# Products with 64 stationary columns dealt in turn to the two halves of a PSUM bank's rows, in a hybrid attention and RWKV layer

## The chip, the cores and the metric

The kernel runs on one Trainium2 chip, on all 8 NeuronCores at once. The cores don't wait for each other: each computes its own 128 of the 1024 prompt positions and one of the 8 sampled sequences, and for that repeats the recurrent part over the whole prompt. The metric is the device time of the slowest core in microseconds (us). Everything is float32, or float32 split by hand into a high and a low part.

## The reference

One decoder layer: a combined projection, dilated window attention in three groups of four heads, RWKV-7 time mixing with eight heads of 64, gates, and a feed-forward layer with a short convolution. What the change touches computes these parts of it:

```python
# attention, per group; the three groups are merged by softmax of their log denominators
scores = jnp.where(mask, einsum('..qhd,..khd->..hqk', q, k) * dh ** -0.5, -inf)
o = einsum('..hqk,..khd->..qhd', exp(scores - lse), v)
# RWKV-7: per head a 64 x 64 state, token by token
def step(S, inp):
    r_t, w_t, k_t, v_t, na_t, nb_t = inp
    sa = einsum('bhij,bhj->bhi', S, na_t)
    S = S * w_t[:, :, None, :] + sa[..., None] * nb_t[:, :, None, :] + v_t[..., None] * k_t[:, :, None, :]
    return S, einsum('bhij,bhj->bhi', S, r_t)
```

## The kernel before

The recurrence is cut into NT = 8 chunks of 128 tokens. The eight heads lie in NC4 = 4 pairs: in tiles of 128 partitions, head 2c has rows 0 to 63 and head 2c+1 rows 64 to 127. `f` is the pair of these slices, `f = slice(0, 64), slice(64, 128)`. Eight PSUM banks are used: `bank[0..3]` for projections and attention, `bank[4..7]` in rotation for "units", one unit being one bank's worth of small products; `unit(x)` waits until the unit four places earlier has been read out.

The order of the work on each engine is a list written out by hand, `STEPS`: every engine walks it and does its part of each step. No planner reorders it. The steps that matter here:

- For each head pair c = 0 to 3: `tr` turns the prepared rates (L1956), `pa` and `pb` form the masked triangular products of four chunks each. In both, `masked_products` (L1964) gives nk and nt, VectorE masks them to strictly upper triangles (L1457 into `nkt`, L1464 into `nts`; key rows, query columns), and `applied` (L1974, unit "wv") multiplies `nkt` with the values `vtm`. In `pa` kv (L1986) comes before it; in `pb` qq (L1999). ScalarE copies wv's result to `rst` (L1073) and stores it. `nts` goes to memory by way of ScalarE's queue and comes back as `blk`, from which VectorE and GpSimd invert triangles (`inv`, L648, L652) during the key projections. Between `pa` and `pb` of one pair stand the spreading products (L1933) of the next pair; behind `pb` lora (L1913) and projections (L1870).
- For each chunk i: `cross` (L2163), `jt` (L2175), `jx` (L2184), `c64` (L2193), `j64` (L2202) assemble the inverse, `Z` (L2213) applies it, `GC` (`maps`, L2224 and L2225) gives the chunk's map of the state, `chain` (L2236) applies that map to the state. VectorE turns GC's result into `gi`, a 128 x 128 tile per pair with one 64 x 64 block for each of its two heads and zeros beside them (L1699), and adds to the state (L1716).
- Only for the last two chunks: `E` (`readouts`, L2249) and `Y` (`outputs`, L2258, L2262, L2263), which give this core's outputs.
- For each of the four attention head slots h: `sc` (scores, L2103 to L2107, banks 0 to 3), masking, maximum, exponential and division on VectorE and ScalarE, `pt` (transposes, L2116), `pv` (`head_out`: L2124 on TensorE into bank 3, L1620 on VectorE into `oT`). Their steps are interleaved with those of chunks 3 to 6. Behind `pv` come `jt` and `jx` of a later chunk and then the next head's `sc`, which waits for `a_out`, the event of L1620. After the last head `ao` (L2274) multiplies `oT` with the output weights.
- The single queries (a core's two halo positions and its sampled token) have their own attention, products with 12 stationary columns (L2046 to L2082).

The feed-forward part (L2338, L2348) and its weights' transfers come last. A matmul of float32 operands stands in the trace as two weight loads and two matmul records, one pair for each of two passes.

Of the kernel before, what the change touches and what calls it, by code (L numbers as in the profile page):

```python
# [21 lines left out]
ALU = mybir.AluOpType  # L22
# [4 lines left out]
P = 128  # L27
# [9 lines left out]
OWNC = slice(2, 2 + OWN)  # L37
SAMPLE = 2 + OWN
HD = 64
G, H = 3, 4  # L40
AW = G * H * HD
RH = 8
NC4 = RH // 2
# [9 lines left out]
NT = S // P  # L53
BL = 32
# [13 lines left out]
TILES = [(2, t) for t in range(8)] + [(1, t) for t in range(3, 8)] + [(0, t) for t in (6, 7)]  # L68
# [270 lines left out]
class Map:  # L339
# [24 lines left out]
    "zeroed_vector": ("tt_zeroed", "ti_zeroed", "xx_zeroed", "gi_zeroed", "sbd_zeroed", "yv_zeroed", "rd2_zeroed"),  # L364
    "gathered_pool": ("ktail", "gained", "uo_ready"),
    "single_vector": ("s_masked", "s_max", "s_pt", "s_rden", "om12", "oT_single", "qs"),
    "head_vector": ("a_masked", "a_max", "a_ptd", "a_rden", "a_normed", "a_out"),
    "head_scalar": ("s_exp", "a_exp", "a_pt"),
    "head_tensor": ("s_score", "s_turned", "s_att", "a_score", "a_turned", "a_att"),
    "sample_vector": ("smp_in", "smp_a", "smp_b", "smp_c", "smp_done", "y_sample", "y_pad"),  # L370
# [11 lines left out]
class Tally:  # L382
# [15 lines left out]
    def mark(self, name, key=0, by=1):  # L398
        stage = SEM_OF.get(name, name)
        self.raised[stage] = self.raised.get(stage, 0) + by  # L400
        self.events[name, key] = self.raised[stage]
        return self.sem(name), by
# [4 lines left out]
    def at(self, name, key=0):  # L407
        if self.known is None:
            return self.sem(name), 1
        return self.sem(name), self.known[name, key]  # L410
# [11 lines left out]
def build(nc, ins, outs, tally, ctx):  # L422
    mark, loaded, at = tally.mark, tally.loaded, tally.at
    f = slice(0, HD), slice(HD, P)
# [26 lines left out]
    vtm67 = m.put("vtm67", [P, NC4, 2, P])  # L451
# [30 lines left out]
    vtm = mb.put("vtm", [P, NT, P])  # L482
# [3 lines left out]
    nkt = mb.put("nkt", [P, 2, 4, P])  # L486
# [13 lines left out]
    vv = mb.put("vv", [P, len(TILES), H * HD])  # L500
# [14 lines left out]
    bb = mb.put("bb", [P, 2, NC4, P])  # L515
    gi = mb.put("gi", [P, NC4, P])
# [6 lines left out]
    def place(n, t):  # L523

        return cols[n][:, :, t * P:(t + 1) * P]
# [3 lines left out]
    zz, xx = place(0, 2), place(1, 2)  # L529
# [4 lines left out]
    pt = place(0, 6), place(0, 7)  # L534
# [7 lines left out]
    oT = mb.put("oT", [P, 2, W])  # L542
# [5 lines left out]
    sm = mb.put("sm", [P, 2, NC4, HD])  # L548
# [23 lines left out]
    bank = [ctx.enter_context(nc.psum_tensor(f"bank{i}", [P, 512], F32)) for i in range(8)]  # L572
# [711 lines left out]
    def _(dve):  # L1284
        TT = nc.vector.tensor_tensor
        STT = nc.vector.scalar_tensor_tensor
        TS = nc.vector.tensor_scalar
        CP = nc.vector.tensor_copy
# [328 lines left out]

        def head_out(h):
            dve.wait_ge(*at("a_att", h))
            CP(oT[f[h % 2], h // 2, OWNC], bank[3][f[h % 2], 0:P]).then_inc(*mark("a_out", h))  # L1620

        def sample(n):

# [188 lines left out]
        def ffn():  # L1812
# [13 lines left out]
            for m_, ns in enumerate(BANKS_Y):  # L1826
# [10 lines left out]
             "attend": attend, "prepare": prepare,  # L1837
             "ssc": single_scores, "spt": single_turned, "spv": single_out, "som": single_merged,
             "sc": scores, "pt": head_turned, "pv": head_out, "normal": normalised, "smp": sample,
             "cross": cross, "jt": joined, "jx": joined_turned, "c64": cross64, "j64": join64, "GC": maps,  # L1840
             "chain": chain, "E": readouts, "Y": outputs, "ao": attended, "mean": mean, "var": var, "merge": merge, "wo": wo,
# [4 lines left out]
    def _(pe):  # L1846
        MM = pe.matmul
# [3 lines left out]
        def unit(x):  # L1851
            n = UNIT_AT[x]
            if n >= 4:
                pe.wait_ge(*at(*unit_freed(UNITS[n - 4])))
            return bank[4 + n % 4]
# [113 lines left out]
        def applied(c, jj):  # L1969
            out = unit(("wv", c, jj))  # L1970
            pe.wait_ge(*at("unit_out_dve", ("nk", c, jj, 1)))
            for j in range(4):
                for hh in range(2):
                    last = MM(out[:, (2 * j + hh) * HD:(2 * j + hh + 1) * HD], nkt[:, hh, j],  # L1974
                              vtm[:, 4 * jj + j, f[hh]], start=True, stop=True)
            last.then_inc(*mark("unit", ("wv", c, jj)))

        def products_a(c):
            masked_products("nk", c, ktc, 0)
            masked_products("nt", c, sga, 0)  # L1980
            out = unit(("kv", c))
            pe.wait_ge(*at("unit_out_act", ("tr", c, 6)))
            pe.wait_ge(*at("unit_out_dve", ("tr", c, 7)))
            for i in range(NT):
                for hh in range(2):
                    last = MM(out[f[hh], i * HD:(i + 1) * HD], ktm[:, i, f[hh]], vtm[:, i, f[hh]], start=True, stop=True)  # L1986
            last.then_inc(*mark("unit", ("kv", c)))
            applied(c, 0)

        def products_b(c):  # L1990
            masked_products("nk", c, ktc, 1)
            masked_products("nt", c, sga, 1)
            pe.wait_ge(*at("rt", c))
            outs_ = [unit(("qq", c, hh)) for hh in range(2)]
            for i, cols_, at_ in ((NT - 1, OWNC, (0, P)), (NT - 2, slice(0, 2), (2 * P, 2 * P + 2))):
                w = cols_.stop - cols_.start
                for a, t in enumerate((sga, ktc)):
                    for hh in range(2):
                        last = MM(outs_[hh][:, at_[a]:at_[a] + w], t[f[hh], chunk(i)], rt[f[hh], c, cols_],  # L1999
                                  start=True, stop=True)  # L2000
                        if i == NT - 2 and a == 1:
                            last.then_inc(*mark("unit", ("qq", c, hh)))
            applied(c, 1)
# [115 lines left out]
        def head_out(h):  # L2119
            pe.wait_ge(*at("a_masked", (h, 3)))  # L2120
            for n in range(4):
                pe.wait_ge(*at("a_ptd" if n % 2 else "a_pt", (h, n)))
            for n in range(len(TILES)):
                last = MM(bank[3][f[h % 2], 0:P], vv[:, n, h * HD:(h + 1) * HD], pt[n // 8][:, n % 8], start=(n == 0),  # L2124
                          stop=(n == len(TILES) - 1))
            last.then_inc(*mark("a_att", h))

        def sample(n):
# [87 lines left out]
        def maps(i):  # L2216
            x = ("GC", i)
            out = unit(x)
            pe.wait_ge(*at("unit_out_act", ("Z", i, 1)))
            pe.wait_ge(*at(f"bb_loaded{i % 2}", i))  # L2220
            for h in range(RH):
                c, hh = h // 2, h % 2
                b = bb[:, i % 2, c, f[hh]]
                MM(out[f[hh], c * HD:(c + 1) * HD], zz[:, h, 0:HD], b, start=True, stop=True)  # L2224
                last = MM(out[f[hh], (NC4 + c) * HD:(NC4 + c + 1) * HD], b, zz[:, h, HD:P], start=True, stop=True)  # L2225
            last.then_inc(*mark("unit", x))

        def chain(i):
            if i == 0:
                return  # L2230
            x = ("chain", i)
            out = unit(x)
            pe.wait_ge(*at("gi", (i, 1)))
            pe.wait_ge(*at("state", i - 1))
            for c in range(NC4):
                last = MM(out[:, c * HD:(c + 1) * HD], gi[:, c], sm[:, i % 2, c], start=True, stop=True)  # L2236
            last.then_inc(*mark("unit", x))

        def query_parts(i):
            return (lambda c, hh, a: qb[:, c, hh, a]) if i == NT - 1 else (lambda c, hh, a: qbh[:, c, hh, a])  # L2240
# [11 lines left out]
        def outputs(i):  # L2252
            x, w, q = ("Y", i), (P if i == NT - 1 else 2), query_parts(i)
            out = unit(x)
            pe.wait_ge(*at("unit_out_dve", ("E", i)))
            pe.wait_ge(*at("sbd", (i - 1, 1)))
            for c in range(NC4):
                MM(out[:, c * w:(c + 1) * w], sbd[:, c], ee[:, c, 0:w], start=(c == 0), stop=False, skip_group_check=True)  # L2258
            for h in range(RH):
                c, hh = h // 2, h % 2  # L2260
                dst = out[f[hh], c * w:(c + 1) * w]
                MM(dst, zz[:, h, HD:P], q(c, hh, 0), start=False, stop=False, skip_group_check=True)  # L2262
                last = MM(dst, vtm67[:, c, i - (NT - 2), f[hh]], q(c, hh, 1), start=False, stop=(h == RH - 1),  # L2263
                          skip_group_check=True)
            last.then_inc(*mark("unit", x))

        def attended(n):
# [59 lines left out]
        def ffn():  # L2327
            for j in range(KF + LAG):
# [31 lines left out]
             "q": lambda j: own(("q", j)), "kn": key_norm,  # L2360
             "V": values, "ssc": single_scores, "spt": single_turned, "spv": single_out, "som": single_merged,
             "sc": scores, "pt": head_turned, "pv": head_out, "smp": sample, "ga": gate,
             "cross": cross, "jt": joined, "jx": joined_turned, "c64": cross64, "j64": join64, "Z": solved, "GC": maps,
             "chain": chain, "E": readouts, "Y": outputs, "ao": attended, "mean": mean, "var": var, "merge": merge, "wo": wo, "norm2": norm2, "ffn": ffn})


# [114 lines left out]
```

## Time and profile before

| | us |
|---|---|
| three runs, median (lowest to highest) | 681.74 (681.4 to 718.31) |
| the profiled execution | 681.53 |
| its span on the slowest core (core 0) | 679.7 |
| spans of the other cores | 669.6 to 677.8 |

The page gives busy time by engine, the busy share in 40 slices of the span, the chain of work that ended last, and the costliest groups of instructions; all of it for core 0. PE is TensorE, DVE is VectorE, ACT is ScalarE, POOL is GpSimd. "Idle before" is what an engine waited ahead of an instruction, with the instruction that released it. The granted clock of TensorE was 0.985 of full speed over core 0's span, 0.987 to 0.995 on the others.

### The profile page before, as it was taken

The page shows a single profiled execution, that of the slowest core. Times are in us where ns is not written, and L with a number is a line of the kernel's source. Part 1 is how long each engine was busy: PE and PEld are TensorE (multiplying, and loading weights), DVE is VectorE, ACT ScalarE, POOL GpSimd, SP SyncE. Part 2 cuts the span into 40 slices and gives each one's busy share as a digit, 9 for nine tenths or more (in the row PEclk, how much of TensorE's full clock was granted, in tenths as well). Part 3 has the DMA queues.
Part 4 walks back from the last instruction along what each step waited for, and adds up shares of the span by engine and source line. Part 5 has one row for each costly group of instructions (what it writes and reads, how often), then busy time and mean ns, then how long its engine had stood idle before and what let it go on. Part 6 is the DMA issues. An engine that isn't in the chain of part 4 may idle for free.

```text
span 679.7 us, 14422 instructions; the slowest of 8 cores (669.6 to 679.7 us)
## 1 busy us (share of the span) xinstructions
PE 644.0 (95%) x5971; PEld 588.9 (87%) x5971; DVE 366.8 (54%) x694; ACT 239.2 (35%) x538; POOL 104.8 (15%) x167
## 2 busy tenths in 40 slices
PE   4889999999998999989999999999999899999998
PEld 2689998989988999789989785888799899999997
DVE  0891845653656657899523562667636343333332
ACT  4645544436436222311221130433232043333332
POOL 0002220300302515396420000000000000000000
PEclk9999989999999999999999999799999999999999
DMA  8800264165043255040996953423123878788886
GB/s 255 258 31 3 92 162 131 42 172 162 32 142 97 71 155 160 32 154 13 279 249 177 232 160 113 122 71 105 46 94 108 290 226 276 257 290 279 274 288 212
DMA packets 79547, 107.27 MB, mean 158 GB/s; under 512 B 28759, under 2 KB 58906, under 8 KB 79418
## 3 DMA queue, kind: packets, MB, share of 16 engines
q1 hardware_dynamic: 60644, 94.78, 46.0%
q10 hardware_dynamic: 18838, 11.57, 5.5%
q8 instruction: 48, 0.79, 0.5%
q14 instruction: 17, 0.14, 0.1%
HBM read 92.03 MB, written 17.71 MB: 161 GB/s over the span
## 4 chain that ended last, share of the span: by engine, by line
PE 71%; DVE 12%; DMA 10%; issue 3%; ACT 2%; SPq 1%; POOL 1%; DVEq 0%; POOLq 0%; ACTq 0%
PE bank L1870 14%; PE bank L2338 10%; PE bank L2025 7%; PE bank L2348 5%; DMA wraw<-in_wst 4%; PE bank L2150 3%; PE bank L2213 3%; DVE krt L1484 3%; PE bank L2124 2%; PE bank L1956 2%; PE bank L1974 2%; PE bank L1964 2%; DMA xraw<-in_xp 2%; DMA cols<-in_st 2%; PE bank L1885 1%
## 5 line engine op out<-in xcount | busy, mean ns | idle before, releaser
L1870 PE MATMUL bank<-xhi,whi 128*128 128x342 f32 (+2 forms) x312 | 102.7, 329 | 6.5 <-DVE xlo L1314 3.5
L1870 PE MATMUL bank<-xhi,wlo 128*128 128x342 f32 (+2 forms) x312 | 99.7, 320 | 0.0
L1870 PE MATMUL bank<-xlo,whi 128*128 128x342 f32 (+2 forms) x312 | 99.5, 319 | 0.0
L2338 PE MATMUL bank<-xn,wraw 128*128 128x132 f32 x672 | 79.6, 277 | 1.2 <-DMA wraw<-in_wst 1.1
L2338 PEld LDWEIGHTS bank<-xn,wraw 128*128 128x128 f32 x672 | 77.2, 190 | 2.1 <-DMA wraw<-in_wst 2.0
L1870 PEld LDWEIGHTS bank<-xhi,whi 128*128 128x128 f32 x312 | 59.7, 191 | 12.7 <-issue 5.9
L1870 PEld LDWEIGHTS bank<-xlo,whi 128*128 128x128 f32 x312 | 59.6, 191 | 0.4
L1870 PEld LDWEIGHTS bank<-xhi,wlo 128*128 128x128 f32 x312 | 59.4, 190 | 0.0
L933 POOL COPY uo<-ug 128x5 f32<-128x5 f32 x44 | 8.3, 189 | 312.4 <-ACT ug L1264 312.4
L1818 DVE SCALAR_TENSOR_TENSOR cv<-ug,par,cv 128x131 f32<-128x131 f32 x44 | 15.6, 355 | 70.7 <-ACT cv L1268 70.5
L875 POOL TENSOR_TENSOR wlo<-wraw,whi 128x1024 fp32r<-128x1024 f32 x17 | 42.6, 2513 | 65.3 <-ACT whi L1152 64.4
L2348 PE MATMUL bank<-hh__149,wraw 128*128 128x131 f32 x352 | 43.3, 276 | 1.8 <-issue 1.6
L2348 PEld LDWEIGHTS bank<-hh__149,wraw 128*128 128x128 f32 x352 | 41.0, 189 | 3.0 <-issue 3.0
L1484 DVE RECIPROCAL krt<-krt 128x342 f32<-128x342 f32 (+3 forms) x18 | 31.7, 1759 | 14.6 <-ACT krt L1172 14.6
L1262 ACT ACTIVATE ug<-bank 128x130 f32<-128x130 f32 x44 | 12.2, 278 | 72.2 <-PE bank L2338 68.9
L2025 PE MATMUL bank<-whi,xhi 128*128 128x256 f32 x120 | 35.0, 291 | 1.7 <-DVE qn L1492 1.4
L2025 PE MATMUL bank<-whi,xlo 128*128 128x256 f32 x120 | 34.5, 287 | 0.0
L2025 PE MATMUL bank<-wlo,xhi 128*128 128x256 f32 x120 | 34.3, 286 | 0.0
L2150 PE MATMUL bank<-xown,wraw 128*128 128x132 f32 x256 | 32.6, 280 | 0.0
L2150 PEld LDWEIGHTS bank<-xown,wraw 128*128 128x128 f32 x256 | 30.0, 189 | 0.7
L1218 ACT ACTIVATE cols<-bank 128x512 f32<-128x512 f32 x16 | 9.6, 599 | 58.6 <-PE bank L2213 58.5
L873 POOL TENSOR_SCALAR whi<-wraw 128x1024 fp32r<-128x1024 f32 x10 | 11.4, 1136 | 111.3 <-PE bank L1870 104.3
(339 smaller groups left out, 1299.1 us busy)
## 6 DMA issues: line engine op xcount, KB each, us to landing
wraw<-in_wst SPq DMA_DIRECT2D x128, 512.0 KB, 5.2
xraw<-in_xp SPq DMA_DIRECT2D x6, 684.0 KB, 11.4
nq<-nts ACTq DMA_DIRECT2D x16, 256.0 KB, 3.6
rd<-rst ACTq DMA_DIRECT2D x4, 1024.0 KB, 4.8
ntc<-nq SPq DMA_DIRECT2D x8, 512.0 KB, 6.0
cols<-rd SPq DMA_DIRECT2D x8, 512.0 KB, 5.0
bd_<-bst ACTq DMA_DIRECT2D x4, 512.0 KB, 4.7
bb<-bd_ SPq DMA_DIRECT2D x8, 256.0 KB, 6.2
```

The costliest lines, as they stand in the source:

```text
L875: nc.gpsimd.tensor_tensor(lo, raw, hi.bitcast(F32), ALU.subtract)\
L1484: nc.vector.reciprocal(r, r).then_inc(*mark("k_rstd", n))
L1818: STT(c, u[:, 1:1 + UC], par1("cw1", n), c, ALU.mult, ALU.add).then_inc(*mark("tap1", n))
L1870: last = MM(bank[n % 4][:, 0:w], w_[a][:, k], xp[c][:, k, first:first + w], start=(k == 0 and (a, c) == (0, 0)), stop=(k == KD - 1 and a = ...
L1956: last = pe.transpose(out[:, j * P:(j + 1) * P], src[u // 2][:, chunk(4 * (u % 2) + j)], C("ident"))
L1964: last = MM(outs_[hh][:, j * P:(j + 1) * P], left[f[hh], chunk(i)], cp[f[hh], chunk(i)], start=True, stop=True)
L1974: last = MM(out[:, (2 * j + hh) * HD:(2 * j + hh + 1) * HD], nkt[:, hh, j], vtm[:, 4 * jj + j, f[hh]], start=True, stop=True)
L2025: last = MM(bank[n % 4][0:rows, 0:H * HD], left, wp[a][:, :, k], start=(k == 0 and (a, b) == (0, 0)), stop=(k == KD - 1 and a == 1))
L2150: last = MM(out[:, 0:W], wraw[:, B_AT[b] % NR, k], xown[:, k, 2:RWN], start=(k == 0), stop=(k == KD - 1))
L2213: last = MM(out[:, j * P:(j + 1) * P], tt[i % 2][:, 4 * n + j], rr[i % 2][:, 4 * n + j], start=True, stop=True)
L2338: last = MM(bank[n % 4][:, 0:W], wraw[:, B_AT[b] % NR, k], (xg if n < UNNORMED else xn2)[:, k], start=(k == 0), stop=(k == KD - 1))
L2348: last = MM(bank[4 + n // 3][:, n % 3 * UC:(n % 3 + 1) * UC], wraw[:, B_AT[b] % NR, n], hh_[:, k % 2], start=(k == 0 and n % 3 == 0), stop ...
```

## The change

Which products go to which half of a bank's rows, and in which order:

- `applied` (wv): the product with all 128 columns of `nkt` is made in two. The first 64 columns, which have no entries in the lower 64 rows, are multiplied with rows 0 to 63 alone and go to bank rows 0 to 63; the last 64 columns, with all 128 rows, to bank rows 64 to 127.
- `head_out`: the 15 products go in turn to bank rows 0 to 63 and 64 to 127, as two sums. VectorE copies one of them, in two pieces of 32 rows, to the head's rows of `oT`, waits, and adds the other (new event `a_moved`).
- `maps` (GC) and `outputs` (Y): same products, ordered so that the half changes at each.
- `chain`: four products with all of `gi` become eight with its 64 x 64 blocks.
- The single queries' products stay.

```diff
         def head_out(h):                                   # VectorE
             dve.wait_ge(*at("a_att", h))
-            CP(oT[f[h % 2], h // 2, OWNC], bank[3][f[h % 2], 0:P]).then_inc(*mark("a_out", h))
+            home, away = HD * (h % 2), HD * (1 - h % 2)
+            for q in (0, BL):
+                CP(oT[home + q:home + q + BL, h // 2, OWNC], bank[3][away + q:away + q + BL, 0:P]).then_inc(*mark("a_moved", h))
+            dve.wait_ge(*at("a_moved", h))
+            own_rows = oT[f[h % 2], h // 2, OWNC]
+            TT(own_rows, bank[3][f[h % 2], 0:P], own_rows, ALU.add).then_inc(*mark("a_out", h))
...
         def applied(c, jj):                                # TensorE from here on
             for j in range(4):
                 for hh in range(2):
-                    last = MM(out[:, (2 * j + hh) * HD:(2 * j + hh + 1) * HD], nkt[:, hh, j],
-                              vtm[:, 4 * jj + j, f[hh]], start=True, stop=True)
+                    to = slice((2 * j + hh) * HD, (2 * j + hh + 1) * HD)
+                    MM(out[f[0], to], nkt[f[0], hh, j, f[0]], vtm[f[0], 4 * jj + j, f[hh]], start=True, stop=True)
+                    last = MM(out[f[1], to], nkt[:, hh, j, f[1]], vtm[:, 4 * jj + j, f[hh]], start=True, stop=True)
...
         def head_out(h):
             for n in range(len(TILES)):
-                last = MM(bank[3][f[h % 2], 0:P], vv[:, n, h * HD:(h + 1) * HD], pt[n // 8][:, n % 8], start=(n == 0),
-                          stop=(n == len(TILES) - 1))
+                last = MM(bank[3][f[n % 2], 0:P], vv[:, n, h * HD:(h + 1) * HD], pt[n // 8][:, n % 8], start=(n < 2),
+                          stop=(n >= len(TILES) - 2))
...
         def maps(i):
-            for h in range(RH):
-                c, hh = h // 2, h % 2
-                b = bb[:, i % 2, c, f[hh]]
-                MM(out[f[hh], c * HD:(c + 1) * HD], zz[:, h, 0:HD], b, start=True, stop=True)
-                last = MM(out[f[hh], (NC4 + c) * HD:(NC4 + c + 1) * HD], b, zz[:, h, HD:P], start=True, stop=True)
+            for c in range(NC4):
+                for hh in range(2):
+                    MM(out[f[hh], c * HD:(c + 1) * HD], zz[:, 2 * c + hh, 0:HD], bb[:, i % 2, c, f[hh]], start=True, stop=True)
+                for hh in range(2):
+                    last = MM(out[f[hh], (NC4 + c) * HD:(NC4 + c + 1) * HD], bb[:, i % 2, c, f[hh]], zz[:, 2 * c + hh, HD:P],
+                              start=True, stop=True)
...
         def chain(i):
             for c in range(NC4):
-                last = MM(out[:, c * HD:(c + 1) * HD], gi[:, c], sm[:, i % 2, c], start=True, stop=True)
+                for hh in range(2):
+                    last = MM(out[f[hh], c * HD:(c + 1) * HD], gi[f[hh], c, f[hh]], sm[f[hh], i % 2, c], start=True, stop=True)
...
         def outputs(i):
-            for h in range(RH):
-                c, hh = h // 2, h % 2
-                dst = out[f[hh], c * w:(c + 1) * w]
-                MM(dst, zz[:, h, HD:P], q(c, hh, 0), start=False, stop=False, skip_group_check=True)
-                last = MM(dst, vtm67[:, c, i - (NT - 2), f[hh]], q(c, hh, 1), start=False, stop=(h == RH - 1),
-                          skip_group_check=True)
+            for c in range(NC4):
+                for hh in range(2):
+                    MM(out[f[hh], c * w:(c + 1) * w], zz[:, 2 * c + hh, HD:P], q(c, hh, 0), start=False, stop=False,
+                       skip_group_check=True)
+                for hh in range(2):
+                    last = MM(out[f[hh], c * w:(c + 1) * w], vtm67[:, c, i - (NT - 2), f[hh]], q(c, hh, 1), start=False,
+                              stop=(c == NC4 - 1), skip_group_check=True)
```

## Rows read from the trace of the kernel before

**Rows 1.** The page, part 1: busy us, share of the span, instructions.
```profile
PE 644.0 (95%) x5971; PEld 588.9 (87%) x5971; DVE 366.8 (54%) x694; ACT 239.2 (35%) x538; POOL 104.8 (15%) x167
```

**Rows 2.** Busy time by stretch; then clock, DMA share and GB/s.
```profile
89.00:135.00 46.00, 45.32 (x395) 43.13 (x396) 26.09 (x44) 19.72 (x42) 4.96 (x4) 0.96 0.46 124
421.00:515.00 94.00, 91.17 (x1081) 77.82 (x1071) 55.71 (x101) 30.41 (x39) 0.00 (x0) 0.95 0.26 79
```

**Rows 3.** Groups by line and shape, TensorE: busy us, mean ns | idle before.
```profile
L2193 PE MATMUL bank<-ti,ntc 64*64 64x64 f32 x128 | 9.7, 227 | 0.9 <-issue 0.9
...
L2225 PE MATMUL bank<-cols,bb 128*64 128x64 f32 x128 | 8.3, 222 | 0.0
```

**Rows 4.** The chain that ended last, 97 to 100 us: start us, us, what.
```profile
97.43 1.08 PE bank L1986 x32
98.51 1.93 PE bank L1974 x16
```

**Rows 5.** Timeline of TensorE in narrow windows: start us, us, line, form.
```profile
450.94 0.28 PE L2213 MATMUL bank<-cols 128*128 128x128 f32 x1
451.15 0.32 PE L2193 MATMUL bank<-ti,ntc 64*64 64x64 f32 x2
...
452.01 0.28 PE L2193 MATMUL bank<-ti,ntc 64*64 64x64 f32 x2
452.22 0.34 PE L2224 MATMUL bank<-bb,cols 128*64 128x64 f32 x4
...
453.08 0.34 PE L2225 MATMUL bank<-cols,bb 128*64 128x64 f32 x4
453.35 0.27 PE L2202 MATMUL bank<-cols 64*64 64x64 f32 x1
...
457.36 0.49 PE L2116 MATMUL bank<-cst,sc 128*128 128x128 f32 x3
457.69 0.33 PE L2236 MATMUL bank<-sm,gi 128*128 128x64 f32 x2
```

**Rows 6.** The chain, 441 to 514 us: head product, E, Y's first and next.
```profile
441.31 3.46 PE bank L2124 x30
...
508.72 1.05 PE bank L2249 x16
...
511.71 0.38 PE bank L2262 x4
...
513.66 1.10 PE bank L2274 x8
```

**Rows 7.** Timeline of VectorE around a head's product, and the next scores.
```profile
441.22 0.86 DVE L1657 COPY cols<-bank 32x256 f32<-32x256 f32 x2
444.81 0.28 DVE L1620 COPY oT<-bank 64x128 f32<-64x128 f32 x1 [2.73 <-PE bank L2124]
...
445.88 0.85 DVE L1672 COPY cols<-bank 32x256 f32<-32x256 f32 x2
...
445.81 1.05 PE bank L2103 x2
```

**Rows 8.** The chain, 239 to 249 us, and VectorE's waits, 247 to 305.
```profile
239.38 1.93 PE bank L1974 x16
...
DVE itmp L648 <- DMA blk<-blkd: 0.8, 1, 0.8
```

**Rows 9.** Chain at two rounds of L1922, and clock from 91 to 92.
```profile
89.11 1.94 PE bank L1922 x18
91.05 4.33 PE bank L1956 x24
...
136.51 1.93 PE bank L1922 x18
138.44 2.97 PE bank L1956 x24
...
91.00:92.00 1.00, 1.00 (x6) 1.00 (x6) 0.00 (x0) 1.00 (x1) 0.00 (x0) 0.50 2.57 446
```

More of the change, by code:

```diff
@@ L366 @@
     "single_vector": ("s_masked", "s_max", "s_pt", "s_rden", "om12", "oT_single", "qs"),
-    "head_vector": ("a_masked", "a_max", "a_ptd", "a_rden", "a_normed", "a_out"),
+    "head_vector": ("a_masked", "a_max", "a_ptd", "a_rden", "a_normed", "a_moved", "a_out"),
     "head_scalar": ("s_exp", "a_exp", "a_pt"),
```

## The prediction

> **What bounds the kernel now.** I read the page first [rows 1]: TensorE's matmuls fill 95% of the span, no other engine more than 54%. An average over unlike stages proves little, so next came the busy times of the stretches that the change touches [rows 2]: matmuls fill 45.3 of 46 us where the rates are prepared (89 to 135 us) and 91.2 of 94 us where the heads' attention and the state chain alternate (421 to 515 us). What TensorE spends or saves there moves the end almost one for one. The chain of waits agrees: it runs through the products that the change edits [rows 4, 6, 7, 8]. A float32 matmul stands as two records: L2225 issues 64 matmuls (8 in each of 8 calls) and has 128 records [rows 3]. Steps below are from one record's start to the next one's; where a row merges several, the last start is the row's end less one duration.
>
> **What two column halves are worth, by the rows.** L1986 has 64 stationary columns and changes the half at each product: 32 records take 1.08 us, 0.034 each [rows 4]. E's L2249 alternates too, with 128 moving columns: 16 records in 1.05 us, 0.066 each; L2124 has that shape, all on one half: 30 records in 3.46 us, 0.115 each [rows 6]. So alternation halves the cost, if nothing else changes. GC already has two products on one half and then two on the other: its 32 records fill 452.22 to 453.35, 1.13 us [rows 5], as fast as L1986. Y is ordered the same way: 32 records from 511.71 to 513.66, 0.061 each [rows 6], no slower than E. Regrouping GC and Y is therefore worth 0.0; what could be lost or won is one step at either end, 0.05 us a call.
>
> **What a change of array shape costs, by the rows.** Within one shape the step goes on: L2116's last of three starts at 457.36 + 0.49 - 0.27 = 457.58 and L2236, also 128 rows by 128 columns, at 457.69, 0.11 later, the ordinary step [rows 5]. Between shapes it doesn't. L2193 is 64 rows by 64 columns; its last record starts at 452.01 + 0.28 - 0.22 = 452.07 and L2224, 128 by 64, follows at 452.22: 0.15 instead of 0.06. L2225's last starts at 453.20 and L2202, 64 by 64, at 453.35: 0.15 the other way. L2213, 128 by 128, to L2193: 0.21. L2193 writes only the upper 64 bank rows, yet L2224's first record on the idle lower half waits too: a free half doesn't excuse the change. After one the first step is long: L2193's first two records fill 0.32, so 0.32 - 0.22 = 0.10 lies between their starts; then 0.06 [rows 3, 5]. A plain reading: the array finishes what it has before another shape enters.
>
> The Trainium skill, "TensorEngine Tiling (Array Packing)", Tiling Modes, says that changing the mode, not just the tile, drains TensorE. By that rule, which the trace bears out with its 0.15 us, the triangle products below lose; with no such drain they would take L1986's time.
>
> **wv (applied, L1974), 8 calls.** Removed: 8 products of 128 by 128 stationary, 16 records in 1.93 us [rows 4]. Added: 16 products, in turn 64 rows by 64 columns on the lower bank rows and 128 by 64 on the upper: 32 records and a change of shape at every product. Without cost for the changes it takes L1986's 1.08: 0.85 less a call. With it a pair is 0.10 (between the two records of the small one) + 0.15 (change) + 0.11 (two records of the large one; L2224's first four fill 0.34, two on each half, so 0.34 - 0.22 = 0.12 at most) + 0.15 = 0.51; 8 pairs 4.1 us, 2.15 more than 1.93. Low: second records follow at 0.06, 0.42 a pair, 3.4 us, +1.45. High: each change costs the 0.21 of the other pair of shapes, 0.63 a pair, 5.0, +3.1. I take +2.15, since both changes of exactly these two shapes stand in the trace.
>
> Behind wv on TensorE wait, in turn, L1933, the next L1964 or L1913 and the next block's projections; all move later. ScalarE's copy to rst is late with it, no loss in itself. The chain passes L1974 in seven calls, the last at 239.38; the eighth stands behind the masked triangles, whose way through memory to blk is longer: VectorE waits 0.8 us for blk [rows 8]. So it costs 2.15 - 0.8 = 1.35. Sum: 7 x 2.15 + 1.35 = **+16.4**.
>
> **The heads' product (head_out, L2124), 4 heads.** Same 15 products, halves in turn, one shape. 15 pairs at E's (1.05 - 0.27) / 7 = 0.11, 14 steps, and 0.21 to the next shape: 1.75, against 3.46: -1.7; I take -1.65 as the first step is longer. -6.6 in all. Added on VectorE: instead of one copy of 0.28 [rows 7] two copies of 32 rows, a wait and an addition of 64 rows. A 32 x 256 copy takes 0.42 (jx's two 0.85 [rows 7]), so half as long is 0.21 to 0.29; the addition as the old copy, 0.29: in all 0.75 to 0.9, some 0.6 more. Behind it on VectorE stand the copies of jt and jx (from 445.88), then the scores' masking; on TensorE the next scores (L2103, 445.81) wait for a_out, which came at 445.09. Cover: jt and jx. At 0.9 a_out lands 0.1 after them; x 3 = +0.3. If that cover were gone it would be 0.6 x 3 = 1.8. Net **-6.3**. Nothing else takes the gain: jt also waits for cross's copies on VectorE, which end at 442.08 [rows 7], before a product that begins at 441.31 and lasts 1.75.
>
> **chain (L2236), 7 calls.** 4 products of 128 by 128 become 8 of 64 by 64 in opposite corners: one shape, but between others. Now 9 steps of 0.11 = 1.0 from the transpose before to the one behind. Then 0.21 + 0.10 + 6 x 0.06 + 0.15 = 0.82 (two streams of eight records). -0.2 x 7 = **-1.4**; bounds 0 and -2.
>
> **The clock.** At 91 us the granted clock is 0.50, the 1.2 GHz level: L1956's 24 records take 4.33 us, 1.36 more than the 2.97 of the same 24 records in the next round, where L1922 stands ahead of it too, at 136.51 [rows 9]. Before it fell TensorE did L1922's products with two moving columns; it fell after one of the four runs of L1922 and not after the others. wv would leave the array idle for a part of each 4.1 us, as L1922 did for 1.9; I allow the fall after two of its eight calls: 2 x 1.4 = **+2.8** (bounds 0 and 8 x 1.4 = 11).
>
> **Sum.** The profiled execution took 681.53 us (span 679.7 plus 1.8 around it), 0.2 below the median of 681.74. 681.5 + 16.4 - 6.3 - 1.4 + 2.8 = **693.0 us**.
>
> **Rivals.**
> A, forecast: shapes alternate at a price. With wv's low and no clock fall 681.5 + 10.8 - 7.7 = 684.6; with five falls 697; with wv's high 701. Chance 0.83.
> B, other side: the array takes a 64-row product on one half beside a 128-row one on the other, as both are 64 columns wide. For it: L1986's full overlap of halves. Against: L2193 to L2224, where the half was idle. wv -0.85 x 8 = -6.8, so 681.5 - 6.8 - 6.3 - 1.4 = 667.0. It decides where the time falls below before's: from a pair under 0.37 us (1.93 / 8 = 0.24, plus the 7.7 / 8 / 8 = 0.12 that the other edits save). Chance 0.12.
> C, the change doesn't do what it says: halves on the same contraction rows don't overlap for L2124. 693.0 + 6.6 = 699.6. E against L2124 speaks against it. Chance 0.02. The Trainium skill, "TensorE: Matmul & The Clock Gate", Part 3, The mechanism, lets a weight load overlap running matmuls only where the row group differs; L1986's 0.034 a record on the same 128 rows disagrees, and the measurement decides.
> D, VectorE becomes the bound in the heads: its three instructions cost double and jt's and jx's copies hold up the rest, +0.9 x 4 = 3.6: 696.6. Against: VectorE has 55.7 of 94 us of work there [rows 2]. Chance 0.03.
>
> **Range and chances.** 683 to 702: it holds A, C and D but for A's tails and leaves B out. Faster or slower means by over 2%, about what a measurement can tell here: below 668 or above 695.4. B lies at that edge, half of it and little else: faster 0.08. A is above 695.4 with more than three clock falls or dear changes, 0.3 of it, with C and D: slower 0.30. Same 0.62.
>
> **What the profile after will show.** If right: the L1974 pair of lines takes about 4.1 us a call with 32 records, steps of 0.15 between shapes; the heads' product about 1.75; chain about 0.8 between transposes; GC and Y unchanged; the three VectorE instructions of a head in 0.9 us and scores at most 0.1 late. L1974's pair at 1.1 us a call would make B true and the prediction wrong on its sign; falls of the granted clock after wv in most calls would put the time above 697.

## The result, and the profile after

The changed kernel takes 713.94 us (median; four runs from 707.03 to 747.55, the longest with one die at a lower clock and left out of the comparison). Against the kernel before, timed beside it, the ratio is 1.044, 95% interval 1.029 to 1.060: slower, by about 30 us. 693 was forecast, and 702 was the end of the range. The profiled execution took 715.88 us. The page, part 1, and spans and granted clocks:

```profile
PE 676.6 (95%) x6155; PEld 610.0 (85%) x6155; DVE 369.1 (52%) x702; ACT 239.2 (34%) x538; POOL 104.5 (15%) x167
```

```profile
core 0: 697.5 us, clock 0.965
...
core 2: 714.1 us, clock 0.944
...
die 0 (median of its cores): 700.2 us, clock 0.962
die 1 (median of its cores): 702.4 us, clock 0.964
```

Matmuls still fill 95%, and VectorE is busy for 52% only: the time is TensorE's. What moved beside the products' own time is the granted clock. The dies' medians were 0.989 and 0.993 before. As the clock has two levels, full and half, (1 - granted) x 2 x span is the time at the lower one: for core 2 here 0.056 x 2 x 714.1 = 80 us, for core 0 before 0.015 x 2 x 679.7 = 20 us. Averaged over the cores it is 53 us after and 12 before.

**The triangle products (wv).** The chain on core 2, first call and start of what follows:

```profile
98.49 0.25 PE bank L1980 x2
98.74 0.26 PE bank L1981 x2
...
101.82 0.26 PE bank L1981 x2
102.08 0.40 PE bank L1980 x2
...
102.88 3.06 PE bank L1938 x35
```

and the second call's end:

```profile
112.12 0.26 PE bank L1980 x2
112.37 0.40 PE bank L1981 x2
...
113.99 0.40 PE bank L1981 x2
114.39 2.58 PE bank L1918 x8
116.97 4.95 PE bank L1875 x24
```

The same work in the kernel before, in the same place of the chain:

```profile
100.44 1.91 PE bank L1933 x36
...
107.89 1.52 PE bank L1913 x8
109.41 3.99 PE bank L1870 x24
```

L1980 is the 64 by 64 product, L1981 the 128 by 64 one. A pair takes 0.51 us, to the hundredth what the handovers of [rows 5] gave, so a call at the full clock is 8 x 0.51 = 4.1 us. But at 102.08 the pair goes to 0.80: the clock has fallen inside the call, and it stays down for what stands behind it. L1938 (before: L1933) takes 3.06 instead of 1.91, L1918 (before: L1913) 2.58 instead of 1.52, L1875 (before: L1870) 4.95 instead of 3.99. Busy time by stretch on core 2, of the first call, behind it, of the second and behind it; the granted clock is the number behind POOL's, and it is at the lower level for most or all of the two stretches behind the calls:

```profile
98.00:103.00 5.00, 5.00 (x55) 3.87 (x51) 0.97 (x2) 0.68 (x2) 0.00 (x0) 0.90 0.55 161
103.00:106.00 3.00, 3.00 (x37) 2.85 (x35) 1.17 (x3) 0.52 (x1) 0.00 (x0) 0.60 0.00 0
109.00:114.00 5.00, 5.00 (x43) 3.78 (x41) 1.44 (x5) 0.00 (x0) 0.00 (x0) 0.83 0.43 118
114.00:117.00 3.00, 3.00 (x11) 1.48 (x11) 0.00 (x0) 1.67 (x2) 0.00 (x0) 0.50 0.52 135
```

In the kernel before it is 1.00 in both calls and right behind them (core 0):

```profile
98.00:101.00 3.00, 3.00 (x46) 2.87 (x44) 1.02 (x2) 1.12 (x2) 0.00 (x0) 1.00 0.85 246
106.00:108.00 2.00, 2.00 (x18) 1.93 (x20) 0.85 (x4) 0.08 (x1) 0.00 (x0) 1.00 0.80 243
```

The other head pairs repeat it, and so do the other cores: of the 64 calls on the eight cores 56 have a fall of the clock inside or right behind them, where the kernel before has 2. The first product of the value projections, the next stage, shows the sum on the slowest cores, in the timelines of before (core 0) and after (core 2):

```profile
295.10 0.36 PE L2025 MATMUL bank<-whi,xhi 128*128 128x256 f32 x1
```

```profile
328.93 0.36 PE L2031 MATMUL bank<-whi,xhi 128*128 128x256 f32 x1
```

It comes 33.8 us late; averaged over the eight cores, 31.9 us (326.1 against 294.2).

**Heads, chain, GC.** Chain and VectorE's timeline after, one head:

```profile
481.05 0.61 PE bank L2244 x16
...
483.32 1.93 PE bank L2130 x30
485.26 0.52 PE bank L2181 x13
...
486.29 1.11 PE bank L2109 x2
```

```profile
485.29 0.61 DVE L1622 COPY oT<-bank 32x128 f32<-32x128 f32 x2 [1.18 <-PE bank L2130]
485.94 0.28 DVE L1625 TENSOR_TENSOR oT<-bank,oT 64x128 f32<-64x128 f32 x1
486.25 0.42 DVE L1670 COPY ti<-bank 32x256 f32<-32x256 f32 x1
```

The heads' product takes 1.93 us for 3.46 [rows 6], the chain's 0.61 in the chain of waits. VectorE's end is 0.61 + 0.28, 0.93 from its first copy's start to the end of the addition, and the next scores start at 486.29, 0.07 after it. From L2130's start to L2109's are 2.97 us; before, from 441.31 to 445.81, 4.50: 1.53 saved a head. GC's sixteen products go on at 0.12 us for four records as before.

On core 2 two things were added that no part of the change is shown to cause. One is a wait of 4.1 us on the transfer `cols<-in_st`; in the kernel before the cores wait 0 to 2.5 us for it, in experiment 2, which leaves wv as it was, up to 6.1. The other is a long stay at the low clock, from 460 to 481 us; its middle:

```profile
463.00:479.00 16.00, 16.00 (x106) 14.23 (x105) 7.58 (x12) 5.75 (x6) 0.00 (x0) 0.50 0.34 97
```

Stays of the same 20 us stand on single cores of kernels with the old wv too: core 7 of experiment 2, core 2 of experiment 7.

### The profile page after: what moved, and what is told of

It reads as the page before. It is cut to its first block, busy times and chain, and to the rows that moved or that the text cites. A ratio compares the mean times of both kernels' runs of the same rounds, so it can differ in the third digit from the quotient of the medians.

```text
span 714.1 us, 14798 instructions; the slowest of 8 cores (691.4 to 714.1 us)
## 1 busy us (share of the span) xinstructions
PE 676.6 (95%) x6155; PEld 610.0 (85%) x6155; DVE 369.1 (52%) x702; ACT 239.2 (34%) x538; POOL 104.5 (15%) x167
## 4 chain that ended last, share of the span: by engine, by line
PE 76%; DVE 10%; DMA 7%; issue 2%; ACT 2%; SPq 1%; POOL 1%; DVEq 0%; POOLq 0%; ACTq 0%
PE bank L1875 16%; PE bank L2347 9%; PE bank L2031 6%; PE bank L2357 5%; PE bank L2156 4%; DMA wraw<-in_wst 4%; PE bank L1981 3%; PE bank L2219 3%; PE bank L1980 3%; DVE krt L1484 2%; PE bank L1969 2%; PE bank L2327 2%; PE bank L1961 2%; DMA cols<-in_st 2%; DMA xraw<-in_xp 2%
## 5 line engine op out<-in xcount | busy, mean ns | idle before, releaser
L1875 PE MATMUL bank<-xhi,whi 128*128 128x342 f32 (+2 forms) x312 | 105.4, 338 | 6.2 <-DVE xlo L1314 3.5
L1875 PE MATMUL bank<-xhi,wlo 128*128 128x342 f32 (+2 forms) x312 | 101.2, 324 | 0.0
L1875 PE MATMUL bank<-xlo,whi 128*128 128x342 f32 (+2 forms) x312 | 101.2, 324 | 0.0
L1875 PEld LDWEIGHTS bank<-xhi,whi 128*128 128x128 f32 x312 | 61.5, 197 | 13.6 <-issue 7.3
L1875 PEld LDWEIGHTS bank<-xlo,whi 128*128 128x128 f32 x312 | 61.5, 197 | 0.6
L1875 PEld LDWEIGHTS bank<-xhi,wlo 128*128 128x128 f32 x312 | 60.9, 195 | 0.0
L2156 PE MATMUL bank<-xown,wraw 128*128 128x132 f32 x256 | 35.5, 296 | 0.0
L1345 DVE SCALAR_TENSOR_TENSOR xv<-bank,mu,tmix 128x342 f32<-128x342 f32 x12 | 6.9, 573 | 51.6 <-ACT tmix L1002 51.5
L2156 PEld LDWEIGHTS bank<-xown,wraw 128*128 128x128 f32 x256 | 32.8, 204 | 0.9
```

The costliest lines, as they stand in the source:

```text
L1875: last = MM(bank[n % 4][:, 0:w], w_[a][:, k], xp[c][:, k, first:first + w], start=(k == 0 and (a, c) == (0, 0)), stop=(k == KD - 1 and a = ...
L2156: last = MM(out[:, 0:W], wraw[:, B_AT[b] % NR, k], xown[:, k, 2:RWN], start=(k == 0), stop=(k == KD - 1))
```

## The experiments

Theory S: each change between a 64-row and a 128-row product empties the array, and the light stretch that this makes of wv brings TensorE's clock down, for wv and for what follows. Its rivals are H (the clock falls come from the heads' and the chain's lighter products), N (the number of products costs, not the changes between shapes) and L (any wv that long would do the same).

Ratios are to the kernel before, timed in the same rounds.

**1. wv alone.** Kernel before with the wv edit only (the `applied` part of the diff).

> The kernel before with the wv edit alone. Theory S (every change between 64-row and 128-row products empties the array, 16 changes a call, and this light work makes the granted clock fall in and behind wv): a call takes 4.1 us or more instead of 1.93, the clock falls at nearly every call, and the time is above that of the full change, since the 7 to 8 us that heads and chain save are missing: 715 to 720 us, +5%. Rival H (the clock falls of the changed kernel come from the heads' and the chain's lighter products, wv costs only its direct 16 us): 697 to 699 us.

Ratio 1.047 (1.036 to 1.059); the granted clocks of all eight cores lie between 0.950 and 0.968:

```profile
die 0 (median of its cores): 707.5 us, clock 0.966
die 1 (median of its cores): 706.8 us, clock 0.967
```

wv alone makes the whole loss and brings the clock down alone. H falls.

**2. The rest without wv.** The changed kernel with `applied` as before.

> The changed kernel with wv as before. Theory S: the heads save 4 x 1.5, the chain 7 x 0.3, GC and Y nothing: 681.5 - 8 = 673 to 674 us, clock falls as before. Rival H (their lighter products bring the clock down): 685 to 700 us, with granted clocks near 0.96.

Ratio 0.995 (0.990 to 1.000), dies' clocks 0.992 and 0.987. The clock stays; the gain is smaller than forecast by its middle value (3.6 us for 8), though 7 us are within the interval.

**3. One shape for both halves.** Kernel before with

```diff
-                    last = MM(out[:, (2 * j + hh) * HD:(2 * j + hh + 1) * HD], nkt[:, hh, j],
-                              vtm[:, 4 * jj + j, f[hh]], start=True, stop=True)
+                    to = slice((2 * j + hh) * HD, (2 * j + hh + 1) * HD)
+                    MM(out[f[0], to], nkt[:, hh, j, f[0]], vtm[:, 4 * jj + j, f[hh]], start=True, stop=True)
+                    last = MM(out[f[1], to], nkt[:, hh, j, f[1]], vtm[:, 4 * jj + j, f[hh]], start=True, stop=True)
```

> The kernel before with wv made in two halves that alternate, but both with all 128 rows (the lower half of the bank multiplies the zeros of the triangle too), so that one shape stays. Theory S: a call takes 1.1 us like kv's L1986, no clock fall beyond those of before, 681.5 - 6.8 = 675 us. Rival N (sixteen small products instead of eight are what costs, whatever their shape): 4.1 us a call as in the changed kernel, 697 us or more.

Ratio 0.994 (0.989 to 0.999), where 675 us, 0.990, was expected. Here are sixteen products as in the change, and more array work, as the lower half now also multiplies the triangle's 64 rows of zeros. The chain on core 0, second call (L1975 and L1976 are the two halves):

```profile
105.89 0.20 PE bank L1975
106.09 0.01 PE bank L1976
106.10 0.05 PE bank L1975
...
106.97 1.53 PE bank L1913 x8
```

From 105.89 to 106.97 is 1.08 us a call: halves with equal rows run side by side. N falls.

**4. The change's products, grouped by shape.** Kernel before with

```diff
+            for half in range(2):
+                for j in range(4):
+                    for hh in range(2):
+                        to = slice((2 * j + hh) * HD, (2 * j + hh + 1) * HD)
+                        if half:
+                            last = MM(out[f[1], to], nkt[:, hh, j, f[1]], vtm[:, 4 * jj + j, f[hh]], start=True, stop=True)
+                        else:
+                            MM(out[f[0], to], nkt[f[0], hh, j, f[0]], vtm[f[0], 4 * jj + j, f[hh]], start=True, stop=True)
```

> The kernel before with wv's sixteen products of the full change (64 rows by 64 columns, and 128 by 64), but first all eight small ones and then all eight large ones: one change of shape inside a call instead of fifteen, and no overlap of halves. Theory S: 2 x 16 steps of 0.058 us + 0.15 = 2.0 to 2.2 us a call, +0.2 x 8: 682 to 684 us, clock as before. Rival N (the products themselves cost, not the changes between them): 695 us or more.

Ratio 1.008 (1.003 to 1.013), at or above the upper end of the 682 to 684 us expected, and clocks of 0.985 to 0.997, as before. The chain on core 4:

```profile
106.74 1.07 PE bank L1979 x16
107.81 1.08 PE bank L1977 x16
108.89 1.53 PE bank L1913 x8
```

2.15 us a call, and L1913 behind it at the full clock. The very same products as in the change, in another order, cost half: it is the changes between shapes that cost, not the small products.

**5. Shape changed after every second product.** Kernel before with the loop of the change, ordered so:

```diff
             for j in range(4):
                 for hh in range(2):
                     to = slice((2 * j + hh) * HD, (2 * j + hh + 1) * HD)
                     MM(out[f[0], to], nkt[f[0], hh, j, f[0]], vtm[f[0], 4 * jj + j, f[hh]], start=True, stop=True)
+                for hh in range(2):
+                    to = slice((2 * j + hh) * HD, (2 * j + hh + 1) * HD)
                     last = MM(out[f[1], to], nkt[:, hh, j, f[1]], vtm[:, 4 * jj + j, f[hh]], start=True, stop=True)
```

> The kernel before with wv's products of the full change, the half and the shape changing after every second product: 7 changes inside a call instead of 15. Theory S, price per change: four groups pairs of 0.10 + 0.06 + 0.06 + 0.15 + 0.11 + 0.06 + 0.06 + 0.15 = 0.75 us, 3.0 us a call, +1.07 x 7.6 = +8 us direct, and part of the clock falls: 690 to 700 us, between wv_grouped and wv_alone. If the price were per call and not per change, the time would be that of wv_alone, 1.047 times before.

Ratio 1.010 (1.004 to 1.017), between experiments 4 and 1. The chain on core 1, the core with the lowest clock, second call:

```profile
107.25 0.38 PE bank L1978 x4
107.63 0.37 PE bank L1975 x4
108.00 0.38 PE bank L1978 x4
108.37 0.60 PE bank L1975 x4
108.97 0.62 PE bank L1978 x4
...
110.82 2.58 PE bank L1913 x8
```

At the full clock a call is 4 x 0.75 = 3.0 us. The three orders give a price: 1 change inside the call 2.15 us, 7 changes 3.0, 15 changes 4.1. So 0.85 / 6 and 1.1 / 8: **0.14 us a change**. Here the clock fell in 5 of the 64 calls, on three cores, which have 0.977 to 0.985; the other five have 0.990 or more.

**6. As long, but with the array full.** Experiment 3's products, each issued four times:

```diff
-            for j in range(4):
+            for j in [j for _ in range(4) for j in range(4)]:
```

> The kernel before with wv in alternating halves of one shape (all 128 rows), issued four times over (each time the same results in the same places), so that a call takes about as long as in the changed kernel, 4 x 1.0 = 4.1 us, but with a full array. It splits the loss of the changed kernel in two. Theory S (the clock falls because the shape changes leave the array mostly empty): only the direct time is added, 681.5 + 16.4 = 698 us, 1.024 times before, and the cores' time at the low clock stays near the 12 us of before. Rival L (any wv of that length and form shifts or delays the rest so that the clock falls, or what I took for clock loss is other waiting): 712 us or more, 1.045 and above, with 40 us and more at the low clock.

Ratio 1.013 (1.005 to 1.021); the clocks of all cores are 0.992 to 1.000:

```profile
die 0 (median of its cores): 688.2 us, clock 0.993
die 1 (median of its cores): 687.3 us, clock 0.996
```

No call has a fall in or behind it. Experiment 1's kernel and this one spend about the same 4 us in a call. Their profiled spans differ by 20.5 us on average over the cores (708.5 and 688.0), and the low clock's time by 46 us (53 and 7), half of which is 23. The first product of the next stage comes at 310.0 here on average, 15.8 after the kernel before: that is the direct price. The changed kernel comes at 326.1, 16.1 later still: that is the clock. L falls, and the loss is split. The split is good to some 2 us: a call takes 3.7 to 3.9 us here and 4.0 to 4.1 at the full clock in the changed kernel, 1.8 us less over the eight calls, and four cores stood still for 1.3 to 2.2 us in one call.

Theory S's number was missed all the same: 698 us, 1.024, was expected and lies outside the interval. By the profile, what stands behind the value projections is 2.7 us shorter here than before (378.0 and 380.8), and the slowest core, 691.0, is only 3.0 above the average.

**7. The heads' product alone.** The diff's two `head_out` parts on the kernel before.

> The kernel before with the heads' product alone changed (TensorE's two sums, VectorE's two copies, wait and addition). Theory: L2124's stretch takes 1.9 us instead of 3.46, the next scores are at most 0.1 us late: -6 us, 0.991 times before. Rival D (VectorE's longer end eats it): 1.0 times before.

Ratio 0.988 (0.980 to 0.996): -8 us in the middle, -3 to -14 by the interval, -6 forecast. Its profile has the same 1.93 us, and the changed kernel's shows 1.53 us saved a head: D falls.

**8 and 9. The chain alone, and the order of GC and Y alone.**

> The kernel before with the chain's four 128 by 128 products as eight 64 by 64 in opposite corners, nothing else. Theory: from the transpose ahead to the one behind 0.8 us instead of 1.0, and VectorE's addition to the state 0.2 to 0.3 earlier, seven times: -1.4 to -2 us, 0.997 times before, not to be told from it by time; the profile has to show it. Rival: the two changes of shape at its ends (0.21 and 0.15) cost what the halves give: no gain in the profile either.

> The kernel before with GC's and Y's products regrouped alone (half changed at each product instead of after every second). Theory: 32 records of GC take 1.13 us as before, those of Y at 128 columns 1.95: 0 us, ratio 1.00. Rival: halves changed at every product overlap better than before: up to 0.3 us a call, ten calls, -3 us.

Ratios 0.996 (0.991 to 1.000) and 0.996 (0.991 to 1.001): neither can be told from 1. The profile shows what each does. The chain of waits with the chain's edit alone (core 5), and before:

```profile
458.68 1.09 PE bank L2116 x8
459.77 0.61 PE bank L2237 x16
460.38 0.92 PE bank L2116 x7
```

```profile
456.76 1.09 PE bank L2116 x8
457.85 0.85 PE bank L2236 x8
```

0.24 us less to the point from which VectorE goes on. With the order alone, Y in the chain on core 4:

```profile
512.80 0.37 PE bank L2262 x4
513.17 0.22 PE bank L2265 x4
...
514.70 0.31 PE bank L2276
```

32 records in 514.70 - 512.80 = 1.90 us, as the 1.95 of [rows 6].

**10. The whole change with experiment 3's wv.**

> The whole change, but with both halves of wv on all 128 rows, so that wv keeps one shape. Theory S: the savings add up, wv -0.94 x 7.6 = -7, heads -6, chain -2: 681.5 - 15 = 667 us, about 0.98 times before; by the two measured parts (0.9941 and 0.9947) it would be 0.989. Rival O (the saved time comes back as low clock or as waits on VectorE): 0.99 to 1.0.

Median 671.93 us, ratio 0.980 (0.974 to 0.986); dies' spans 660.6 and 661.8, clocks 0.991 and 0.990. By the terms of theory S, 0.98, the parts add up, and O falls. The two measured parts of experiments 2 and 3 would give 0.989, just outside the interval; with intervals of half a per cent of their own, the two can still agree. The kernel beats both, the one before and the changed one: the one difference from the changed kernel is that wv's lower half takes 128 rows instead of 64.

## Why the prediction was wrong

**Right: the mechanism of the direct loss, and the sign.** Changing between 64-row and 128-row products costs what the handovers in the trace before showed: 0.51 us a pair forecast, 0.51 measured; 4.1 us a call. The direct sum of +16.4 stands against 15.8 for a wv of about the same length with the clock intact. Rival B, the free overlap, doesn't hold for unequal rows; it does hold for equal ones (experiment 3), as forecast.

**Right in kind, near in size: heads, chain, order.** -1.65 a head was forecast and is -1.53, with the scores started 0.07 us behind a_out and the cover of jt and jx almost used up. The chain gives 0.24 and not 0.2. GC and Y give nothing. Together 7.7 were forecast; from the value projections on, the profiled kernel after is 5.6 us shorter on average over the cores (375.2 against 380.8), with 3 us more at the low clock there. Rivals C and D fall.

**Wrong: the step "The clock", +2.8 us.** I allowed the fall after two of eight calls, from the one of four runs of L1922 that had been followed by one, at 1.4 us each. The clock fell in or right behind 56 of the 64 calls on the eight cores, on core 2 of the changed kernel every one, and once down it slowed not one group but several: in one head pair 0.25 to 0.3 us inside the first call, 1.15 in L1938, some 0.8 inside the second call, 1.06 in L1918 and 0.96 in L1875, 4.2 us in all; four pairs make 17. The average over the cores is 16.1. It was the largest uncertain term and I had written its upper bound as 11, by taking one slowed group per fall; even the bound was too low. The likelihood too was read from the wrong rows. L1922 is light for 1.9 us; wv is light for 4.1, twice as long, and L1922's single fall told nothing of that. Experiment 5 stands between: its calls of 3.0 us had falls in 5 of 64. The prediction did say what falls in most calls would mean, a time above 697.

**Left out: the slowest of eight.** The terms are those of one core. In the profiled execution before, the slowest core was 4.7 us above the cores' average of 675.0; after, 12.8 above 701.3. The account of the profiled spans closes so: 31.9 until the value projections, -5.6 behind them, +8.1 for the slowest core, 34.4 us = 714.1 - 679.7. Most of the 8.1 is not shown to be the change's. Core 2 reached the value projections 2.8 us later than the average; the other 10.0 came behind them, where it had the wait and the long stay at the low clock. Over the three compared executions of the changed kernel the slowest core is 12.8, 8.5 and 6.7 us above the average, 9.3 on average; over 41 of the kernel before, timed beside the experiments, it is 6.0. So the cores' spread makes some 3 us of the loss, and 34.4 less the other 5 is the 30 of the ratio.

What stays open: why the clock stayed low on core 2 from 460 to 481 us, where the kernel before had stays of 10 and 14 us on two cores in about the same part; and the waits on `cols<-in_st`.

## What to carry to other kernels

Two products on the two column halves of the array ran side by side here when both took 128 rows (1.08 us a call), and not when one took 64 and the other 128 (4.1 us). Letting the smaller product take the rows of zeros too was worth more than the work it skipped; each change of shape cost 0.14 us. Before splitting a product, look in the trace for a handover between the two shapes and multiply it by the number of changes. Where an edit makes TensorE wait for itself over some us, price the clock as well, with every group that runs behind it until the clock is back. And compare cores' averages beside the slowest core: a stay at the low clock on one core can look like a part of the change.

## What the runs showed that was not expected

- The clock cost as much as the stalls that brought it down: 16.1 us beside 15.8, though the stalls are all inside eight calls of 4 us.
- Light and dense work of the same length differ that sharply: the kernel of experiment 6 has less low clock (7 us on average) than the kernel before (12).
- With wv split, some cores stood still once inside an early call, for up to 2.4 us, without a cause that the profile shows; core 6 of experiment 3, first call:

```profile
101.89 0.27 PE L1975 MATMUL bank<-vtm,nkt 128*64 128x64 f32 x1 [2.43 <-issue]
```

Four of its eight cores have it. So have four in experiment 6, three in experiment 10 and two in experiment 4, where the halves don't alternate; the changed kernel has none. The cause is open.
